# Transformer kernel in fp32: first expert's weights loaded during the mixer, used in the order 2, 3, 0, 1, and the residual joined half by half across three block boundaries

## The chip, the cores and the metric

One core of a Trainium2 chip runs the whole program. The metric is the device time of one execution in microseconds. All arithmetic is fp32; the dense products are made as three products of parts (fp32r high and low halves).

## The reference

A first block and a second block, on 256 tokens of width 1024:

```python
# first block
x = x + _mixer(x, ...)                # mLSTM, gated conv and attention branches, merged @ w_out
x = x + _expert_choice_ffn(x, ffn_norm_g, w_router, w_e_gate, w_e_up, w_e_down)
# second block, two layers
x = x + gmlp_mixer(rms_norm(x, a_norm[0]), ...)
x = x + swiglu(rms_norm(x, ffn_norm[0]), ffn_w_gu[0], ffn_w_down[0])
k, v = shared_kv(x, kv_norm, kv_w)
x = x + diff_attention(rms_norm(x, b_norm[0]), k, v, ...)
x = x + swiglu(rms_norm(x, ffn_norm[1]), ffn_w_gu[1], ffn_w_down[1])
return rms_norm(x, final_norm)
```

The expert layer has 16 experts, each with gate and up of 1024x1536 and down of 1536x1024. Each expert takes its top 32 tokens by a softmax over the router's logits, and adds its output, weighted, to those tokens.

## The kernel before

The program is six blocks of code in a row, each written by hand for the five engines and ended by a barrier of all: mixer, experts, gated block (gmlp), FFN (swiglu), attention (diff_attention), FFN. Order and waits are written out; there is no scheduler.

**Dense layers.** Weights come in granules through a ring (`Stream`): SP issues `load(g)` when the low half of granule g minus ring size is made; ACT copies a granule into a high half (`split_hi`, L148), DVE or GpSimd subtracts it to make the low half (`split_lo`, L158), and PE makes for each 128x128 block of tokens three matmuls of 512 columns (L170 to L172). The FFN has the same in its own helpers (L1987, L2000). The mixer has 82 granules of 512 KB or less in a ring of six slots, the rest granules of 1 MB in the six slots of `m.ring`. In the mixer a list `steps`, one entry per granule, puts the small work of the branches between the granules.

**Between blocks.** The residual `m.x` is tokens by width. A block's last sums are added to it by DVE (`add_to_x`, L1684, halves of 512 columns, one call for each half; in the FFN L2214). The next block begins with `turn_tokens` (L225): 16 transposes of 128x128 on PE into four banks of PSUM, two chunks of 128 columns to a bank; then ACT writes each chunk times the norm's gain as high part (`norm_hi_act`, L237), and DVE its low part (`norm_lo_dve`, L243). The first granule's matmuls wait for chunk after chunk. In attention both are done for two gains, `bq` and `kv` (L2321, L2472). The factor of the norm itself is made from `m.x` on ACT (`norm_act`, L201) and GpSimd (`norm_pool`), and applied later.

**Experts.** The weights of one expert are 8 units of gate and up (0 to 3 gate, 4 to 7 up; 128x3072, 1.5 MB) and a down matrix in two parts (1.5 and 4.5 MB). Units 0 to 3 live in `m.ring`, 4, 5 and the first down part in `m.ring2`, 6 and 7 in `m.mid`, which is the mixer's granule ring; the second down part lives in `m.e_ring`, and expert 1's units 0 and 1 in `m.spare`. PE counts `used` after each unit, and SP's loads for the next expert wait for it: unit i of expert 1 for i + 1 units used. Expert e makes 32 matmuls for a unit (L1505), a gather for the next expert (L1479), the down product (L1523) and a scatter (L1489). Before the first expert there is a chain: logits, softmax, transposes, four rounds of max and replace on DVE, rank (L1569), transposes of rank (L1473), gather; beside it PE runs `WARM` matmuls whose result nobody uses (L1470).

In the mixer SP loads expert 0's unit 0 once its granules up to `n_gran - 2` are issued and the branches a and c and the convolution are done, since their scratch lies in `m.ring`:

```python
if g == n_gran - 2:
    sp.wait_ge(yalo, A_HEADS); sp.wait_ge(yclo, C_HEADS // 2); sp.wait_ge(conv_step, 4 * B_TAPS)
    load_expert(sp, m, I, 0, 0)
```

## Time and profile before

| | us |
|---|---|
| three runs | 1537.8, 1538.79, 1539.15 (median 1538.79) |
| profiled execution | 1538.38 |
| its span | 1536.6 |
| PE busy | 1353.2 (88%) |
| DVE, ACT, GpSimd busy | 528.4, 481.2, 197.9 |
| DMA moved | 446.83 MB, mean 291 GB/s |

The execution's own time is 1.8 us more than the span from its first to its last instruction. Each character of a line of slices stands for 38.4 us. The blocks lie, by PE's first matmul in each, at 0 (mixer), 280.7 (experts), 942.9 (gated block), 1035.1 (FFN), 1224.2 (attention), 1342.1 (second FFN).

### The profile page before, as it was taken

What the parts mean: (1) busy time and instruction counts of PE and PEld (TensorE: products, weight loads), DVE (VectorE), ACT (ScalarE), POOL (GpSimd) and SP (SyncE); (2) the same over time, 40 slices, a digit from 0 to 9 for tenths busy, and PEclk for the clock granted to TensorE, in tenths of its full rate; (3) what the DMA queues carried; (4) which work ended last, traced back from release to release, by engine and by line L of the source; (5) the groups of instructions that cost most, each with busy time, mean ns of one, the idle gap of its engine ahead of it and who ended that gap; (6) DMA issues with size and microseconds to landing.
All of it is one profiled execution on the core that took longest, in us unless ns stands there. A gap on an engine that the chain in (4) does not pass through costs nothing. (4 is left out here: it accounts for less than half of the span.)

```text
span 1536.6 us, 18612 instructions
## 1 busy us (share of the span) xinstructions
PE 1353.2 (88%) x7520; PEld 893.2 (58%) x7520; DVE 528.4 (34%) x899; ACT 481.2 (31%) x739; POOL 197.9 (13%) x128
## 2 busy tenths in 40 slices
PE   8999999997777877767777877999999999899998
PEld 7888888542232323222223332878888778788886
DVE  5997777310000000000000001735333526653334
ACT  6766653300000000000000001635444457554443
POOL 0020000000000000000000000362322182122221
PEclk9999999988788888787788779999999999999999
DMA  7664348999999999999999999836565454265640
GB/s 249 188 184 124 110 150 325 407 430 433 433 434 428 433 434 431 433 434 436 430 429 436 431 433 420 312 120 213 171 200 184 157 199 136 91 212 172 201 160 28
DMA packets 111089, 446.83 MB, mean 291 GB/s; under 512 B 7864, under 2 KB 60472, under 8 KB 97600
## 3 DMA queue, kind: packets, MB, share of 16 engines
q1 hardware_dynamic: 110464, 445.46, 75.0%
q10 hardware_dynamic: 576, 0.71, 0.1%
q8 instruction: 32, 0.52, 0.1%
q14 instruction: 17, 0.14, 0.0%
HBM read 445.10 MB, written 1.05 MB: 290 GB/s over the span
## 5 line engine op out<-in xcount | busy, mean ns | idle before, releaser
L1505 PE MATMUL ps<-sb_ring,sb_consts 128*32 128x384 f32 x1520 | 166.6, 593 | 81.3 <-DMA sb_ring<-w_e_up 57.6
L170 PE MATMUL ps<-net_whi,sb_xhi 128*128 128x512 f32 x480 | 189.8, 395 | 1.5 <-DVE sb_xlo L2472 1.0
L172 PE MATMUL ps<-net_whi,sb_xlo 128*128 128x512 f32 x480 | 187.1, 390 | 0.0
L171 PE MATMUL ps<-net_wlo,sb_xhi 128*128 128x512 f32 x480 | 187.0, 389 | 0.0
L1505 PEld LDWEIGHTS ps<-sb_ring,sb_consts 128*32 128x32 f32 x1520 | 52.1, 128 | 191.5 <-issue 89.7
L1595 DVE TENSOR_TENSOR sb_sg<-ps,sb_sg 128x384 f32<-128x384 f32 x16 | 8.9, 558 | 383.7 <-PE ps L1505 383.7
L1987 ACT ACTIVATE net_whi<-sb_ring 128x2048 fp32r<-128x2048 f32 x64 | 122.1, 1915 | 58.4 <-PE ps L172 55.4
L2000 DVE TENSOR_TENSOR net_wlo<-sb_ring,net_whi 128x2048 fp32r<-128x2048 f32 x46 | 107.1, 2332 | 58.2 <-ACT net_whi L1987 58.2
L1523 PE MATMUL ps<-sb_e_ring,sb_hT 128*32 128x512 f32 x540 | 98.0, 732 | 29.5 <-DMA sb_e_ring<-w_e_down 29.5
L2000 POOL TENSOR_TENSOR net_wlo<-sb_ring,net_whi 128x2048 fp32r<-128x2048 f32 x18 | 83.7, 4648 | 215.6 <-ACT net_whi L1987 215.6
L170 PE MATMUL ps<-mix_whi,sb_xhi 128*128 128x512 f32 (+2 forms) x272 | 108.4, 398 | 0.6 <-DVE mix_wlo L158 0.6
L172 PE MATMUL ps<-mix_whi,sb_xlo 128*128 128x512 f32 (+2 forms) x272 | 104.5, 384 | 0.0
L171 PE MATMUL ps<-mix_wlo,sb_xhi 128*128 128x512 f32 (+2 forms) x272 | 104.4, 384 | 0.0
L170 PEld LDWEIGHTS ps<-net_whi,sb_xhi 128*128 128x128 f32 x480 | 90.2, 188 | 21.3 <-issue 2.6
L172 PEld LDWEIGHTS ps<-net_whi,sb_xlo 128*128 128x128 f32 x480 | 90.1, 188 | 19.1
L158 DVE TENSOR_TENSOR mix_wlo<-sb_mid,mix_whi 128x1024 fp32r<-128x1024 f32 (+2 forms) x82 | 94.5, 1165 | 18.9 <-ACT mix_whi L148 18.4
L171 PEld LDWEIGHTS ps<-net_wlo,sb_xhi 128*128 128x128 f32 x480 | 90.2, 188 | 17.8
L1446 ACT ACTIVATE sb_consts<-ps 128x256 f32<-128x256 f32 x15 | 5.8, 384 | 286.5 <-PE ps L1515 286.5
L1505 PE MATMUL ps<-sb_mid,sb_consts 128*32 128x384 f32 x496 | 58.5, 627 | 33.1 <-DMA sb_mid<-w_e_up 33.1
L148 ACT ACTIVATE mix_whi<-sb_mid 128x1024 fp32r<-128x1024 f32 (+2 forms) x82 | 80.8, 1023 | 17.6 <-PE ps L172 15.5
L1523 PEld LDWEIGHTS ps<-sb_e_ring,sb_hT 128*32 128x32 f32 x540 | 23.5, 126 | 107.7 <-issue 59.4
L1616 POOL COPY sb_hotgs<-sb_xs 128x256 f32 (+1 forms) x16 | 6.4, 400 | 618.2 <-PE ps L1515 600.1
(364 smaller groups left out, 2036.1 us busy)
## 6 DMA issues: line engine op xcount, KB each, us to landing
sb_ring<-w_e_gate SPq DMA_DIRECT2D x28, 3072.0 KB, 38.9
sb_e_ring<-w_e_down SPq DMA_DIRECT2D x15, 4608.0 KB, 36.3
sb_ring<-ffn_w_gu SPq DMA_DIRECT2D x88, 512.0 KB, 4.7
sb_ring<-w_e_up SPq DMA_DIRECT2D x14, 3072.0 KB, 38.5
sb_mid<-w_e_up SPq DMA_DIRECT2D x13, 3072.0 KB, 39.2
sb_ring<-w_e_down SPq DMA_DIRECT2D x15, 1536.0 KB, 33.9
sb_ring<-ffn_w_down SPq DMA_DIRECT2D x22, 1024.0 KB, 4.9
sb_mid<-w_in SPq DMA_DIRECT2D x40, 512.0 KB, 3.7
```

Source lines behind the costliest of these rows:

```text
L148: act.activation(self.hi[:, g % self.hi_bufs, 0:n], self.ring[:, g % self.slots, 0:n], ACT.Copy).then_inc(self.hi_ready, 1)
L158: eng.tensor_tensor(self.lo[:, g % self.lo_bufs, 0:n], self.ring[:, g % self.slots, 0:n], self.hi[:, g % self.hi_bufs, 0:n].bitcast(F32), ...
L170: pe.matmul(out, hi, whi, start=start, stop=False)
L171: pe.matmul(out, hi, wlo, start=False, stop=False)
L172: return pe.matmul(out, lo, whi, start=False, stop=stop)
L1446: act.activation(gs, ps[:, UP, 0:SEQ], ACT.Copy).then_inc(gs_ready, 1)
L1505: mm = pe.matmul(ps[j * CAP:(j + 1) * CAP, GATE if i < 4 else UP, 0:FJ], xgs[:, k, :], rows[:, q * E_FF + j * FJ:q * E_FF + (j + 1) * FJ], ...
L1523: mm = pe.matmul(ps[j * CAP:(j + 1) * CAP, DOWN[h], :], hT[:, b, j * CAP:(j + 1) * CAP], down_rows(m, o)[:, h * BANK:(h + 1) * BANK], star ...
L1595: dve.tensor_tensor(hs[:, :], ps[:, UP, 0:FJ], sg[:, :], ALU.mult).then_inc(h_ready, 1)
L1616: pool.tensor_copy(hotgs[:, :, :, :], hotg[:, :, bass.ds(e, 1), :].to_broadcast([P, T, J, CAP])).then_inc(hotgs_ready, 1)
L1987: act.activation(st.hi[:, g % st.hi_bufs, 0:n], st.ring[:, g % st.slots, 0:n], ACT.Copy).then_inc(st.hi_ready, 1)
L2000: eng.tensor_tensor(st.lo[:, g % st.hi_bufs, 0:n], st.ring[:, g % st.slots, 0:n], st.hi[:, g % st.hi_bufs, 0:n].bitcast(F32), ALU.subtract ...
```

## The change

Experts:
- `EARLY_AT` lists the granules 69, 72, 75 and 78 (of 82). Behind the load of each, SP loads one of expert 0's units 0 to 3. Ahead of the first it waits for the same data as before and for `qrope_ready`, and loads the small table `c_late` (before, the first load of the experts' block).
- The mixer's buffers for high and low halves are placed so that `m.e_ring` and `m.spare` are not under anything that lives after the last matmul; the second down part of expert 0 and the spare pair are loaded by SP in the mixer's block, once all granules are used.
- `TURN0 = (2, 3, 0, 1)` is the order in which PE uses the gate units of expert 0. SP loads expert 1's unit 2 after one unit used, unit 3 after two; the rest wait as before.
- `WARM` is 3 in place of 4.

Boundaries (gated block to FFN, FFN to attention, attention to FFN). Semaphores `x_half`, `hi_ready` and `lo_ready` now live across blocks.
- The former block adds the first 512 columns to `m.x`, turns them (`LEAD`, 8 transposes) and makes their high and low parts.
- The latter block begins with the matmuls of chunks 0 and 1, while DVE (`finish`) adds the second 512 columns; then PE turns them (`REST`, 8 transposes).
- In the gated block the 8 transposes stand ahead of the second granule of `go1`, with 24 matmuls behind them. In the FFN `last_downs` orders the last sums so that those of the first half end first, with 12 matmuls behind the transposes. In attention they stand behind the last matmul.
- The second weight granule of FFN and attention is split in the new block, before the chunks 4 to 7.

```diff
-WARM = 4
+TURN0 = (2, 3, 0, 1)
+WARM = 3
...
+        EARLY_AT = [n_gran - 13, n_gran - 10, n_gran - 7, n_gran - 4]
...
-                if g == n_gran - 2:
-                    sp.wait_ge(yalo, A_HEADS)
-                    sp.wait_ge(yclo, C_HEADS // 2)
-                    sp.wait_ge(conv_step, 4 * B_TAPS)
-                    load_expert(sp, m, I, 0, 0)
-            for i in range(1, RING + 2):
+                if g in EARLY_AT:
+                    if g == EARLY_AT[0]:
+                        sp.wait_ge(yalo, A_HEADS)
+                        sp.wait_ge(yclo, C_HEADS // 2)
+                        sp.wait_ge(conv_step, 4 * B_TAPS)
+                        sp.wait_ge(qrope_ready, 1)
+                        sp.dma_start(m.rows[:, 0:CAP], I["c_late"][:, 3 * P:]).then_inc(m.late_in, 16)
+                    load_expert(sp, m, I, 0, EARLY_AT.index(g))
+            for i in range(RING, RING + 2):
...
+            sp.wait_ge(st.used, n_gran)
+            load_down(sp, m, I, 0, 1)
+            load_pair(sp, m, I, 1, 0, True)
...
-            sp.dma_start(late[:, :], I["c_late"][:, 3 * P:]).then_inc(late_in, 16)
-            load_down(sp, m, I, 0, 1)
-            load_pair(sp, m, I, 1, 0, True)
             sp.sem_clear(m.mixer_sems)
-            for i in range(2, NS):
+            for n, i in enumerate(TURN0[0:2]):
+                sp.wait_ge(used, n + 1)
+                load_expert(sp, m, I, 1, i)
+            for i in range(RING, NS):
                 load(1, i)
...
-            turn_tokens(pe, m, m.x, NB)
-
             def gate_up(b, it, js=(0, 1)):
...
                         if b == 0:
-                            pe.wait_ge(xlo_ready, c + 1)
+                            if c == 2:
+                                pe.wait_ge(m.x_half, 2 * use - 4)
+                                turn_tokens(pe, m, m.x, NB, REST)
+                            pe.wait_ge(m.lo_ready, base + c + 1)
...
+            def last_downs():
+
+                weights_ready(FN - 2, 0)
+                one_sum(FN - 2, 0, 0)
+                one_sum(FN - 2, 1, 0)
+                turn(FN - 1, 0)
+                one_sum(FN - 2, 0, 1)
+                weights_ready(FN - 1, 0)
+                for t in range(T):
+                    one_sum(FN - 1, t, 0).then_inc(sums_ready, 1)
+                one_sum(FN - 2, 1, 1).then_inc(st.used, 1)
+                pe.wait_ge(m.x_half, use)
+                turn_tokens(pe, m, m.x, [4, 5, 6, 7], LEAD)
+                one_sum(FN - 1, 0, 1)
+                one_sum(FN - 1, 1, 1).then_inc(st.used, 1)
...
-            norm_lo_dve(dve, m, use, NB, m.xhi, m.xlo, gain, xhi_ready, xlo_ready, 0)
-            for i in range(1, 2 + look):
+            finish(dve)
+            w_lo(dve, 1, 0)
+            norm_lo_dve(dve, m, use, NB, m.xhi, m.xlo, gain, m.hi_ready, m.lo_ready, base, range(4, DC))
+            for i in range(2, 2 + look):
...
+            st.split_hi(act, first + 1)
+            st.split_hi(act, first + look)
+            for b in (2, 3, 0, 1):
...
             for f in tail:
                 granule(*f)
+            pe.wait_ge(m.x_half, use + 1)
+            turn_tokens(pe, m, m.x, [0, 1, 2, 3], LEAD)
```

The SP queue at the end of the mixer and the start of the experts, before (L1303 loads one unit, L1329 the first down part, L1331 the second, L1312 a pair of units):

```order
L139 DMA sb_mid<-w_a_out 128x2x512 [waits mix_lo_dve] x4
L139 DMA sb_mid<-w_b_out 128x2x512 [waits mix_lo_dve] x4
L139 DMA sb_mid<-w_out 128x2x512 [waits mix_lo_dve] x7
L1303 DMA sb_ring<-w_e_gate 128x3072 [waits conv_step,yclo,yalo]
L139 DMA sb_mid<-w_out 128x2x512 [waits mix_lo_dve]
L1303 DMA sb_ring<-w_e_gate 128x3072 x3
L1303 DMA sb_ring<-w_e_up 128x3072 [waits yblo]
L1303 DMA sb_ring<-w_e_up 128x3072 [waits merged_ready]
L1329 DMA sb_ring<-w_e_down 128x3072
L1303 DMA sb_mid<-w_e_up 128x3072 [waits mix_lo_dve] x2
L272 UNCONDITIONAL_BRANCH
L1398 UNCONDITIONAL_BRANCH [waits barrier_Pool_Activation_PE_DVE_SP_release]
```

The same place with the change:

```order
L568 DMA sb_rows<-c_late 128x32 [waits conv_step,qrope_ready,yclo,yalo]
L1309 DMA sb_ring<-w_e_gate 128x3072
L139 DMA sb_mid<-w_b_out 128x2x512 [waits mix_lo_dve] x3
L1309 DMA sb_ring<-w_e_gate 128x3072
L139 DMA sb_mid<-w_b_out 128x2x512 [waits mix_lo_dve]
L139 DMA sb_mid<-w_out 128x2x512 [waits mix_lo_dve] x2
...
L1335 DMA sb_ring<-w_e_down 128x3072
L1309 DMA sb_mid<-w_e_up 128x3072 [waits mix_lo_dve] x2
L1337 DMA sb_e_ring<-w_e_down 128x9216 [waits mix_used]
L1318 DMA sb_spare<-w_e_gate 128x6144
L272 UNCONDITIONAL_BRANCH
L1403 UNCONDITIONAL_BRANCH [waits barrier_Pool_Activation_PE_DVE_SP_release]
```

The four gate units moved from behind w_out to between the granules of w_b_out and w_out, and the second down part and the pair from behind the barrier to ahead of it.

PE at the end of attention, before (the semaphore that is printed as `bvar_ready` is the number that `xlo_ready` has in this block):

```order
L170 MATMUL ps<-net_whi,sb_d_yhi 128x512
L171 MATMUL ps<-net_wlo,sb_d_yhi 128x512
L172 MATMUL ps<-net_whi,sb_d_ylo 128x512
L2238 UNCONDITIONAL_BRANCH
L2113 UNCONDITIONAL_BRANCH [waits barrier_Pool_Activation_PE_DVE_SP_release]
L225 MATMUL ps<-sb_consts,sb_x 128x128 x16
L170 MATMUL ps<-net_whi,sb_xhi 128x512 [waits bvar_ready,net_lo_dve]
```

And with the change:

```order
L172 MATMUL ps<-net_whi,sb_d_ylo 128x512
L225 MATMUL ps<-sb_consts,sb_x 128x128 [waits x_half]
L225 MATMUL ps<-sb_consts,sb_x 128x128 x7
L2286 UNCONDITIONAL_BRANCH
L2128 UNCONDITIONAL_BRANCH [waits barrier_Pool_Activation_PE_DVE_SP_release]
L170 MATMUL ps<-net_whi,sb_xhi 128x512 [waits lo_ready,net_lo_dve]
```

Half of the transposes moved ahead of the barrier, behind the last matmul; the other half stands 12 matmuls into the next block.

## Rows read from the trace of the kernel before

**Rows 1.** The page, part 2: 40 slices of 38.4 us.

```profile
GB/s 249 188 184 124 110 150 325 407 430 433 433 434 428 433 434 431 433 434 436 430 429 436 431 433 420 312 120 213 171 200 184 157 199 136 91 212 172 201 160 28
```

**Rows 2.** Windows of 10 us: busy time of PE, PEld, DVE, ACT, POOL; PEclk, DMA share, GB/s.

```profile
210.00:220.00 10.00, 9.80 (x49) 7.91 (x48) 5.65 (x8) 4.75 (x8) 1.97 (x2) 1.00 0.56 169
240.00:250.00 10.00, 10.00 (x49) 8.12 (x48) 9.23 (x14) 3.36 (x7) 0.00 (x0) 1.00 0.77 250
280.00:290.00 10.00, 9.68 (x24) 3.96 (x23) 5.83 (x20) 6.16 (x7) 0.00 (x0) 0.83 1.00 399
```

**Rows 3.** SP's timeline, 202 to 319: start us, us, engine, line, what.

```profile
217.05 10.79 SPq L139 DMA_DIRECT2D sb_mid<-w_b_out  x4
...
244.79 0.39 SPq L1303 DMA_DIRECT2D sb_ring<-w_e_gate  x1
...
261.73 1.46 SPq L1303 DMA_DIRECT2D sb_mid<-w_e_up  x2
...
281.53 0.42 SPq L1312 DMA_DIRECT2D sb_spare<-w_e_gate  x1
300.63 1.62 SPq L1303 DMA_DIRECT2D sb_ring<-w_e_gate  x2
```

**Rows 4.** DMA issues, whole run: KB each, median us to landing.

```profile
sb_spare<-w_e_gate SPq DMA_DIRECT2D x1, 3072.0 KB, 23.4
...
sb_mid<-w_b_out SPq DMA_DIRECT2D x4, 512.0 KB, 3.6
```

**Rows 5.** Timelines of PE and DVE, 271 to 303.

```profile
271.01 1.03 PE L938 MATMUL ps<-sb_consts,sb_x 128*128 128x128 f32 x8
271.80 0.48 PE L170 MATMUL ps<-mix_whi,sb_xhi 128*128 128x512 f32 x1
...
274.64 1.86 PE L952 MATMUL ps<-sb_wr,sb_xs 128*128 128x16 f32 x16
...
280.73 1.92 PE L1460 MATMUL ps<-sb_x,sb_consts 128*128 128x512 f32 x2 [0.32 <-PEq L272]
...
286.21 3.60 PE L1470 MATMUL ps<-sb_x,sb_consts 128*128 128x512 f32 x8
...
295.12 7.37 PE L1505 MATMUL ps<-sb_ring,sb_consts 128*32 128x384 f32 x69 [0.59 <-DVE sb_consts L1582]
...
288.12 0.41 DVE L1569 TENSOR_TENSOR sb_xs<-sb_xs 16x256 f32<-16x256 f32 x1
```

**Rows 6.** Timelines at the boundary from the gated block to the FFN.

```profile
1035.09 1.94 PE L225 MATMUL ps<-sb_consts,sb_x 128*128 128x128 f32 x16 [1.63 <-PEq L1690]
1037.25 0.47 PE L170 MATMUL ps<-net_whi,sb_xhi 128*128 128x512 f32 x1 [0.23 <-DVE sb_xlo L243]
...
1033.49 1.29 DVE L1684 TENSOR_TENSOR sb_x<-ps,sb_x 128x512 f32<-128x512 f32 x2 [9.59 <-PE ps L172]
1036.62 3.23 DVE L243 SCALAR_TENSOR_TENSOR sb_xlo<-ps,sb_cols,sb_xhi 128x256 fp32r<-128x256 f32 x8 [1.84 <-ACT sb_xhi L237]
...
1035.75 3.03 ACT L237 ACTIVATE sb_xhi<-ps,sb_cols 128x256 fp32r<-128x256 f32 x8 [11.16 <-PE ps L225]
```

**Rows 7.** Timelines at the boundary from the first FFN to attention.

```profile
1224.17 1.94 PE L225 MATMUL ps<-sb_consts,sb_x 128*128 128x128 f32 x16 [1.62 <-PEq L1942]
1227.07 0.47 PE L170 MATMUL ps<-net_whi,sb_xhi 128*128 128x512 f32 x1 [0.96 <-DVE sb_xlo L2472]
...
1232.72 0.21 DVE L2479 CUSTOM_DVE_ANT_0 sb_mid<-sb_mid 128x64 f32<-128x64 f32 x1
...
1232.86 4.63 DVE L2479 CUSTOM_DVE_ANT_0 sb_mid<-sb_mid 128x64 f32<-128x64 f32 x1
...
1237.53 0.20 ACT L2326 ACTIVATE sb_lam<-sb_lam 128x2 f32<-128x2 f32 x1 [1.56 <-DVE sb_lam L2479]
...
1232.67 4.73 POOL L158 TENSOR_TENSOR net_wlo<-sb_ring,net_whi 128x2048 fp32r<-128x2048 f32 x1 [37.07 <-ACT net_whi L148]
```

**Rows 8.** Line L908: duration ns min/median/max, first and last start us.

```profile
L908 PE MATMUL ps<-sb_consts,sb_ring x8: 270/272/273, 209.2 to 210.0; 128*128 128x128 f32 x8
```

More of the change, by code:

```diff
@@ L217, in norm_pool_tile, with turn_tokens @@
     pool.tensor_tensor(m.rstd[:, t:t + 1], m.meansq[:, t:t + 1], m.half[:, 0:1], ALU.pow).then_inc(m.rstd_ready, 1)
-def turn_tokens(pe, m, src, banks):
-    for b in range(DC // 2):
+def turn_tokens(pe, m, src, banks, some=range(DC // 2)):
+    for b in some:
         for cc in range(2):
@@ L2129, in gate_up, with weights_ready, one_sum, down @@
                     mm.then_inc(st.used, 1)
-            def down(b, it):
+            def weights_ready(b, it):
+                lo_done(pe, down_index(b), it)
+                pe.wait_ge(alo_ready, shift(it, BLOCKS) + (b + 1))
+            def one_sum(b, t, h):
                 i = down_index(b)
-                lo_done(pe, i, it)
-                pe.wait_ge(alo_ready, shift(it, BLOCKS) + (b + 1))
                 whi, wlo = [x[:, (g0 + i) % st.hi_bufs, :].rearrange("p (k n) -> p k n", n=D) for x in (st.hi, st.lo)]
                 hi, lo = (zhi, zlo) if b == FN - 1 else (ahi, alo)
+                hs = slice(h * BANK, (h + 1) * BANK)
+                out = ps[:, ACC[2 * t + h], :]
+                for k in range(FC):
+                    at_, al_ = hi[:, k, t * P:(t + 1) * P], lo[:, k, t * P:(t + 1) * P]
+                    for n, (a, w) in enumerate(((at_, whi), (at_, wlo), (al_, whi))):
+                        mm = pe.matmul(out, a, w[:, k, hs], start=b == 0 and k == 0 and n == 0, stop=True, skip_group_check=True)
+                return mm
+            def down(b, it):
+                weights_ready(b, it)
                 for t in range(T):
@@ L2140, in down @@
                     for h in range(2):
-                        hs = slice(h * BANK, (h + 1) * BANK)
-                        for k in range(FC):
-                            at_, al_ = hi[:, k, t * P:(t + 1) * P], lo[:, k, t * P:(t + 1) * P]
-                            out = ps[:, ACC[2 * t + h], :]
-                            for n, (a, w) in enumerate(((at_, whi), (at_, wlo), (al_, whi))):
-                                mm = pe.matmul(out, a, w[:, k, hs], start=b == 0 and k == 0 and n == 0, stop=True, skip_group_check=True)
+                        mm = one_sum(b, t, h)
                         if b == FN - 1 and 2 * t + h < 3:
@@ L2203, in _ @@
             part(FN - 1, 0)
-            for g in range(g0 + n_gran, min(g0 + n_gran + look, len(st.pieces))):
-                if st.lows[g][0] is st.lo_dve:
-                    st.split_lo(dve, g)
-            for t in range(T):
+            if not final:
+                st.split_lo(dve, g0 + n_gran)
+                for t in range(T):
+                    dve.wait_ge(sums_ready, t + 1)
+                    ins = dve.tensor_tensor(m.x[:, t, 0:BANK], ps[:, ACC[2 * t], :], m.x[:, t, 0:BANK], ALU.add)
+                ins.then_inc(m.x_half, 1)
+                norm_lo_dve(dve, m, use + 1, [4, 5, 6, 7], m.xhi, m.xlo, col(m, "bq"), m.hi_ready, m.lo_ready, base + DC, range(4))
+            for t in range(T) if final else ():
                 for h in range(2):
```

110 lines of the change are left out of this document (71 added, 39 removed).

## The prediction

> **What bounds the kernel now.** I read the page first, then the windows, then single lines of the SP queue and of PE. The page's line of GB/s [rows 1] shows three parts: until slice 5 the DMA engines move 110 to 250 GB/s, from about 250 us to about 955 us they move 407 to 436 GB/s without a gap, and after that 28 to 213 again. The middle part is the experts: 16 times three matrices of 1024x1536 fp32 are 302 MB, and it is bound by transfer. The windows [rows 2] date its start: 250 GB/s at a busy share of 0.77 in 240:250, while in 210:220 the share is 0.56. Before and after it PE is busy nearly all the time and sets the pace, so there every microsecond taken from PE's own stream counts, and in the middle only what makes the last expert byte land sooner.
>
> **Early loads.** One unit (a quarter of gate or up, 128x3072 fp32) is 1.573 MB; at 432 GB/s it takes 3.64 us. Before, SP issues unit 0 at 244.79 and units 1 to 3 behind the last mixer granule; units 4, 5 and the first down part follow, units 6 and 7 at 261.73, and at the start of the experts' block the second down part (three units) and, at 281.53, the spare pair [rows 3]. The spare pair lands 23.4 us after its issue [rows 4], at 304.9; the first load that waits for PE (expert 1, unit 2) is issued at 300.63 [rows 3]. So the queue never runs dry: behind 304.9 come only transfers that are already queued, and the end of the experts is 304.9 plus the rest of the bytes by the rate.
>
> After the change units 0 to 3 are issued ahead of and among the granules of w_b_out and w_out, the first shortly before 217 [rows 3]. I work out when the queue is dry:
> - The four units need 14.6 us of all engines. Between 215 and 250 the share left free is about 0.4 of 35 us (0.44 in 210:220, 0.23 in 240:250, where unit 0 takes some 0.4 already [rows 2]), 14 to 16 us in all. What spills over falls into the idle time below. Taken: landed by 249.
> - Units 4 to 7 and the first down part keep their waits on the mixer's own data, the last at 261.73, so they are in by about 270, and the engines then idle. A 512 KB granule lands 3.6 us after its issue [rows 4], 1.2 of it at 432 GB/s: up to 2.4 us are a fixed part.
> - The second down part and the spare pair now wait for the last mixer matmul, which ends at about 274.8 (the router's product starts at 274.64 [rows 5]), not for the block's end at 280.7. With 1.6 us of fixed part their 7.86 MB begin at 276.4; at 432 GB/s they are in at 294.6, at the 399 GB/s that 280:290 shows now [rows 2] at 296.1.
> - The first load that waits for PE now needs only the first unit used. PE starts the first expert at 295.12 [rows 5] and reaches three units used at 300.63, 1.84 us each. One idle matmul less (3.60 us for eight passes, 0.90 us for one call [rows 5]) lets rank be turned sooner: DVE has it at 288.53, PE leaves the idle matmuls at 289.8 [rows 5]. So 0.9 us earlier: start 294.2, first unit used 296.1, and with 1.6 to 2.0 us of fixed part bytes flow again at 297.9. The second such load comes 1.8 us later, the third at about 302.3 while two units occupy the queue until 305: from there it never dries.
>
> Gain: 304.9 - 297.9 = 7.0; I take **-6.9 us**. Ends: 8.9 if only the drain at 296.0 counts, 4.0 if the idle matmul gives nothing (0.9), the drain runs at 370 GB/s and the first units at the lower clock take 1 us more. The loss from unit 2 and 3 being used before 0 and 1 is nothing: all four have long landed. PE is in no danger of becoming the bound: it waits for a DMA in each expert.
>
> **Joined boundaries.** At each of the three, 16 transposes stand between the last dense matmul and the next. Eight in a running stream cost 0.87 us (L938 from 271.01 until the next dense matmul at 271.80, and 0.08 by which that matmul starts slower [rows 5]). All 16 are still made, so the joining only saves waits.
> - *Gated block to first FFN.* Now: PE idle 1.63, transposes 1.94, wait 0.23: 3.80 us from the last dense matmul to the next [rows 6]. The 1.63 is DVE's two additions (1.29) and 0.3 of barrier; a barrier with nothing to wait for costs 0.32, as between mixer and experts [rows 5]. Then: 0.32 + 2 x 0.87 = 2.06. The other addition runs beside 12 matmuls (2.72 us), the second half's high and low parts beside another 12. **-1.7 us.**
> - *FFN to attention.* Now 1.62 + 1.94 + 0.96 = 4.5 us [rows 7]; DVE's low parts are late because ACT makes two gains of each chunk. Then 2.06, plus 0.2 because the last block's low half is wanted one sum earlier: -2.2. Against that, ACT now reaches the fourth weight granule 10.6 us after the first dense matmul (behind the exponential at 1237.53 [rows 7]). It will have one more granule to split first (+1.9), four halves fewer (-1.4), start 2.2 us later against PE, and not wait 1.56 for DVE's reduction: 11.7. Its own 1.9 and GpSimd's 4.7 [rows 7] give 18.3; PE comes after 72 matmuls and 8 transposes, at 17.3, a wait of 1.0 (now, by the same sum, 17.2 against 16.3). With what the pieces may be off I count +0.3. **-1.9 us.**
> - *Attention to second FFN.* Today it is a copy of the first (3.80). Then the first half's 8 transposes stand at the very end of the block with nothing behind them, and the block cannot end before their high and low parts are made: ACT starts 0.67 after the transposes, DVE 1.53, and four low parts take 1.62 [rows 6], so the barrier opens 3.16 + 0.30 after their start and 0.87 of transposes still follow: 4.4 us. **+0.6 us.**
>
> Sum: -6.9 - 1.7 - 1.9 + 0.6 = **-9.9 us**. The profiled execution took 1538.38 us (span 1536.6), 0.4 below the median shown, 1538.79. So 1528.5 against the profile's own time and 1528.9 against the median; I take 1528.6.
>
> **A rule weighed.** In attention a DVE reduction of 128x64 elements takes 4.63 us where its twin just before takes 0.21; it starts at 1232.86, and a GpSimd subtraction runs from 1232.67 to 1237.40 [rows 7]. The chain above lets it start after that GpSimd work, hence short. The Trainium skill (SBUF — State Buffer, "Who interferes with whom") says that a DVE instruction with two SBUF inputs and a GpSimd one that reads SBUF exclude each other for the whole instruction. By that rule the 4.63 goes and the sum stands; the trace agrees, since the reduction ends at 1237.49, 0.1 us after GpSimd. If the duration were the instruction's own, ACT's exponential and the fourth granule would come 3.5 us later: the second rival.
>
> **The rivals.**
> 1. *The barrier is dear by itself.* If the 1.63 were mostly the barrier, not DVE's additions, both gains shrink by 1.3 and the third boundary costs 1.3 more: boundaries +0.8 in place of -3.0, time 1532.4. Against it: 0.32 between mixer and experts. 0.12.
> 2. *The reduction is slow on its own*: 1528.6 + 3.5 = 1532.1. For it: no row shows it without GpSimd beside it. Against: its twin. 0.08.
> 3. *The experts gain only the lower end*, 4.0: 1531.5. 0.12.
> 4. *Slower: the mixer's own granules come late.* SP's queue is in order; each of four 1.5 MB units stands ahead of 512 KB granules, and SP now waits before 217.05 for data that it waited for at 244.79 [rows 3]. Those waits are over: PE's L908, which needs the same, runs at 209.2 [rows 8]. For the lateness: a ring of six slots lets SP issue a granule about four ahead of its split, 10.8 us by w_b_out's pace [rows 3], against 3.6 [rows 4] and 3.6 for the unit ahead. It decides from the point where a unit takes over 7 us, below 220 GB/s; then up to 4 x 3.6 us reach PE: 1528.6 + 14.4 = 1543.0. 0.04.
> 5. *The early bytes change nothing* because something else stops the queue after 297: only the boundaries are left, 1535.6. 0.03.
>
> **The numbers.** The forecast has 0.61. The range holds it and rivals 1 to 3: low end 8.9 + 4.2 us below, 1525.3; high end 1532.9. What lies outside is rivals 4 and 5 and tails. 0.2% (3.1 us) is about what a measurement of this kernel can tell from no change; the three runs shown span 0.09%. Hence faster 0.93, within it 0.03, slower 0.04.
>
> **What would show it.** SP: four unit loads between 213 and 242, the spare pair issued at 275 and landed by 297, the first waiting load at about 296. Windows: over 300 GB/s in 210:250, a dip near 270:276, then 430. PE starts the first expert at about 294.2; the last expert ends 6.9 us sooner. Gaps between dense matmuls at the three boundaries: 0.3 + 0.9, 0.3 + 0.9, about 3.5 + 0.9. No 4.63 at the reduction. It would be wrong if the barrier alone showed over 1 us, if ACT waited for mixer weights between 215 and 262, or if DMA went idle after 300.

## The result

| | before | with the change |
|---|---|---|
| median of five executions, us | 1538.79 (1537.69 to 1539.98) | 1532.09 (1528.51 to 1532.19) |
| ratio, 95% interval | | 0.9962 (0.9951 to 0.9973) |
| profiled execution, span | 1538.38, 1536.6 | 1528.51, 1526.6 |

The kernel is faster, by 0.4%, but the executions do not agree on by how much. The profiled one took 1528.51, as forecast; the other four took 1531.94 to 1532.19. By the ratio the change is worth 5.8 us (1532.94), by the medians 6.7, where 10.2 was forecast; 1532.94 is just past the upper end of the stated range, 1532.9. The profile after is therefore read twice: for what it confirms, and for what it does not show.

### The profile page after: what moved, and what is told of

Read it like the earlier page. It is cut to its first block and busy times, and to the rows that moved or that the text cites. A ratio compares the mean times of both kernels' runs of the same rounds, so it can differ in the third digit from the quotient of the medians.

```text
span 1526.6 us, 18609 instructions
## 1 busy us (share of the span) xinstructions
PE 1349.4 (88%) x7518; PEld 893.7 (59%) x7518; DVE 524.7 (34%) x899; ACT 481.2 (32%) x739; POOL 197.0 (13%) x128
## 5 line engine op out<-in xcount | busy, mean ns | idle before, releaser
L170 PE MATMUL ps<-mix_whi,mix_xhi 128*128 128x512 f32 (+2 forms) x272 | 108.5, 399 | 0.6 <-DVE mix_wlo L158 0.6
L172 PE MATMUL ps<-mix_whi,mix_xlo 128*128 128x512 f32 (+2 forms) x272 | 104.6, 385 | 0.0
L171 PE MATMUL ps<-mix_wlo,mix_xhi 128*128 128x512 f32 (+2 forms) x272 | 104.4, 384 | 0.0
L1484 PEld LDWEIGHTS ps<-sb_hot,sb_xn 128*128 128x128 f32 x512 | 71.7, 227 | 24.2 <-issue 21.4
```

Source lines behind the costliest of these rows:

```text
L170: pe.matmul(out, hi, whi, start=start, stop=False)
L171: pe.matmul(out, hi, wlo, start=False, stop=False)
L172: return pe.matmul(out, lo, whi, start=False, stop=stop)
L1484: mm = pe.matmul(ps[:, UP, SEQ + c * CAP:SEQ + (c + 1) * CAP], xn[:, c, t, :], hot0[:, t, :], start=t == 0, stop=t == T - 1)
```

## The profile after, against the forecast

In the page of the changed kernel the fast DMA starts a slice earlier than in [rows 1]:

```profile
GB/s 252 195 179 125 111 197 389 332 434 431 436 432 427 435 433 433 432 433 433 432 430 435 432 433 420 333 122 210 183 201 184 154 208 125 91 213 180 201 155 28
```

SP's timeline of the changed kernel (start us, us, engine, line, what), for [rows 3]:

```profile
213.63 0.43 SPq L1309 DMA_DIRECT2D sb_ring<-w_e_gate  x1
...
238.55 0.47 SPq L1309 DMA_DIRECT2D sb_ring<-w_e_gate  x1
...
274.77 0.33 SPq L1337 DMA_DIRECT2D sb_e_ring<-w_e_down  x1
275.14 0.72 SPq L1318 DMA_DIRECT2D sb_spare<-w_e_gate  x1
296.82 2.16 SPq L1309 DMA_DIRECT2D sb_ring<-w_e_gate  x2
```

PE's timeline of the same kernel, for [rows 5] and the tail of the last expert, whose first matmul stood at 942.92 before:

```profile
280.66 2.05 PE L1465 MATMUL ps<-sb_x,sb_consts 128*128 128x512 f32 x2 [0.32 <-PEq L272]
...
289.79 3.73 PE L1484 MATMUL ps<-sb_hot,sb_xn 128*128 128x32 f32 x32 [0.77 <-DVE sb_hot L1580]
294.11 4.16 PE L1510 MATMUL ps<-sb_ring,sb_consts 128*32 128x384 f32 x28 [0.59 <-DVE sb_consts L1587]
...
936.02 0.41 PE L1806 MATMUL ps<-sb_consts,sb_hotgs 128*128 128x128 f32 x2 [1.01 <-PEq L1359]
```

The dated steps of the forecast are there: units between 213 and 239, the pair at 275.1, the first waiting load at 296.8 (forecast: about 296), the first expert at 294.1, the last expert 6.9 us sooner. The three boundaries, PE again, for [rows 6, 7]:

```profile
1027.91 0.47 PE L170 MATMUL ps<-net_whi,sb_xhi 128*128 128x512 f32 x1 [0.47 <-PEq L1698]
...
1030.76 1.04 PE L225 MATMUL ps<-sb_consts,sb_x 128*128 128x128 f32 x8
...
1215.61 0.47 PE L170 MATMUL ps<-net_whi,sb_xhi 128*128 128x512 f32 x1 [0.48 <-PEq L1954]
...
1329.94 1.09 PE L225 MATMUL ps<-sb_consts,sb_x 128*128 128x128 f32 x8
1333.64 0.47 PE L170 MATMUL ps<-net_whi,sb_xhi 128*128 128x512 f32 x1 [2.60 <-PEq L2286]
```

The wait at the barrier is 0.47 at the first two in place of 1.63 and 1.62, and 2.60 at the third, where nothing stands behind the transposes. By the first transposes behind a later granule (L2194 of the changed kernel, L2155 before: 1045.26 against 1053.99, 1350.96 against 1360.99) and those of attention (1250.18 against 1260.74), the boundaries gave 1.8, 1.8 and -0.5. DVE's reduction is short, for [rows 7]:

```profile
1225.41 0.22 DVE L2538 CUSTOM_DVE_ANT_0 sb_mid<-sb_mid 128x64 f32<-128x64 f32 x1
...
1225.55 0.22 DVE L2538 CUSTOM_DVE_ANT_0 sb_mid<-sb_mid 128x64 f32<-128x64 f32 x1
```

So the pair of profiles adds up to 10.0 us. The experiments ask why the ratio has little more than half of it.

## The experiments

Every run below gives one profile more. Their landmarks fall into groups that agree to 0.1 or 0.2 us, which makes one table of them (us; all of it read from PE's and SP's timelines):

- *start*: first transposes of the mixer's branches (L814 before, L819 with the change);
- *mixer*: from there to the experts' first matmul;
- *chain*: from that to the first expert's first matmul; *load*: SP's first waiting load;
- *rest*: from that load to the tail of the last expert; *experts*: from the experts' first matmul to that tail;
- *third*: from the last transposes for a head in attention to the first turn in the second FFN.

| kernel | start | mixer | chain | load | rest | experts | third |
|---|---|---|---|---|---|---|---|
| before, as shown | 27.88 | 252.85 | 14.39 | 300.63 | 642.3 | 662.2 | 25.1 |
| c4_before | 26.45 | 252.86 | 14.33 | 299.12 | 640.2 | 660.0 | 25.1 |
| b2_boundaries_only | 26.42 | 252.86 | 14.69 | 299.63 | 641.5 | 661.9 | 27.0 |
| c1_placement | 28.78 | 254.23 | 13.60 | 302.11 | 640.6 | 659.7 | 25.1 |
| the change | 26.41 | 254.25 | 13.45 | 296.82 | 639.2 | 655.4 | 25.6 |
| a1_repeat | 26.52 | 254.14 | 15.75 | 299.26 | 639.1 | 657.7 | 27.3 |
| e2_again | 28.09 | 254.20 | 15.62 | 300.76 | 639.8 | 658.3 | 27.3 |
| a2_two_early | 26.43 | 254.21 | 13.46 | 296.81 | 639.2 | 655.4 | 25.6 |
| a3_in_order | 26.24 | 254.20 | 15.58 | 301.97 | 639.6 | 661.1 | 25.6 |
| a4_none_early | 26.35 | 254.12 | 13.03 | 296.36 | 641.3 | 657.2 | 27.2 |
| b1_experts_only | 26.57 | 254.24 | 15.82 | 299.48 | 639.2 | 657.9 | 25.2 |
| b3_third_undone | 26.19 | 254.27 | 13.03 | 296.34 | 639.4 | 655.3 | 25.1 |
| d4_third_again | 28.07 | 254.22 | 15.61 | 300.75 | 639.3 | 657.8 | 25.2 |
| b4_warm4 | 26.15 | 254.28 | 13.68 | 296.96 | 640.8 | 657.4 | 25.6 |
| d1_third_warm4 | 26.41 | 254.11 | 17.19 | 300.56 | 640.2 | 660.2 | 25.1 |
| c2_swap | 26.52 | 254.60 | 15.82 | 299.79 | 639.4 | 658.1 | 25.1 |
| c3_order | 26.45 | 254.10 | 15.71 | 299.10 | 639.3 | 657.9 | 25.1 |
| d2_old_places | 26.45 | 252.83 | 15.80 | 297.91 | 639.9 | 658.5 | 25.1 |
| d3_cover | 28.52 | 254.23 | 13.00 | 298.60 | 639.2 | 655.0 | 27.8 |
| e1_cover_two | 26.40 | 254.21 | 15.56 | 299.01 | 639.4 | 657.8 | 25.6 |

In the tables of times, "before beside it" is the median of the kernel before, run beside that group of runs, with the number of its executions; "same" repeats the line above. An idle call is one of the `WARM` matmuls, or in d3 and e1 one such matmul at the end of attention.

**The change again, and parts of its experts' half.** No edit in the first; then two units early, order 0 to 3, and no unit early:

> The changed kernel again, for the spread: its five executions were 1528.5 once and 1531.9 to 1532.2 four times, and the profile is of the first. Theory A: the four were longer for a reason in the program that the profiled one escaped (two clusters 3.6 us apart); then this run shows both clusters again, and if its profile falls in the longer one, one place of the trace is 3.6 us later than the row of the first profile. Theory B: it was a drift of that chip; then all executions here lie within 1.5 us of each other, near 1528.5 or near 1532.

> The changed kernel with two of the four gate units early (behind granules 69 and 72) and two behind the last mixer granule. By my sum the queue of the former end is dry at 304.9 - 2 x 3.64 = 297.6, as late as the first waiting load brings bytes again (297.9), so theory 1 (the restart is the limit): same as the change within 0.4 us. Theory 2 (the early units delay the mixer's granules in most executions, the fourth rival): 1.8 to 3.6 us shorter than the change where that is in the longer cluster. Theory 3 (bytes early count one for one): 7.3 us longer.

> The changed kernel with gate units used in the order 0, 1, 2, 3; unit 2 of expert 1 is then loaded after three units used, not one. Theory 1 (dry queue until the first waiting load): 2 x 1.84 = 3.7 us longer than the change, the first waiting load at 300.5 in place of 296.8. Rival (the queue is not what bounds there): same within 0.5.

> The changed kernel with the four gate units where they were before (unit 0 behind the last granule but one, 1 to 3 behind the last). By my sum the engines then have 14.6 us more to move behind 250 and are busy without a gap until 304.9, as before the change, so the whole 6.9 us of the experts' term go: 6.9 longer than the change. Rival (half of the term is from the second down part and the spare pair being issued 6 us earlier): 3 to 4 longer.

```diff
a2_two_early
-        EARLY_AT = [n_gran - 13, n_gran - 10, n_gran - 7, n_gran - 4]
+        EARLY_AT = [n_gran - 13, n_gran - 10]
-            for i in range(RING, RING + 2):
+            for i in range(2, RING + 2):
a3_in_order
-TURN0 = (2, 3, 0, 1)
+TURN0 = (0, 1, 2, 3)
-            for n, i in enumerate(TURN0[0:2]):
-                sp.wait_ge(used, n + 1)
+            for n, i in enumerate(TURN0[2:4]):
+                sp.wait_ge(used, n + 3)
a4_none_early
-        EARLY_AT = [n_gran - 13, n_gran - 10, n_gran - 7, n_gran - 4]
+        EARLY_AT = [n_gran - 2]
-            for i in range(RING, RING + 2):
+            for i in range(1, RING + 2):
```

| | median, us (executions) | before beside it | ratio, 95% |
|---|---|---|---|
| a1_repeat | 1531.82 (8: 1529.6 to 1534.1) | 1537.24 (24) | 0.9965 (0.9954 to 0.9975) |
| a2_two_early | 1529.84 (5) | same | 0.9963 (0.9949 to 0.9976) |
| a3_in_order | 1533.85 (11) | same | 0.9983 (0.9974 to 0.9992) |
| a4_none_early | 1534.23 (11) | same | 0.9982 (0.9973 to 0.9991) |

The repeat spreads over 4.5 us, without the two clusters of the first five executions, but a place in the program is behind the spread: the span of its profile is 4.0 us longer than the first, and the time is lost at two places. The first is the chain ahead of the first expert. Windows of the changed kernel's first profile (busy time of PE, PEld, DVE, ACT, POOL; PEclk, DMA share, GB/s):

```profile
280.00:282.00 2.00, 1.68 (x6) 0.74 (x5) 0.43 (x3) 0.91 (x5) 0.00 (x0) 0.66 0.85 369
...
286.00:293.00 7.00, 6.24 (x38) 4.38 (x37) 4.04 (x12) 1.27 (x1) 0.00 (x0) 1.00 1.01 435
293.00:294.00 1.00, 0.52 (x5) 0.41 (x4) 0.37 (x2) 0.00 (x0) 0.00 (x0) 1.00 1.14 492
294.00:298.00 4.00, 3.89 (x28) 1.35 (x32) 1.25 (x3) 0.00 (x0) 0.57 (x2) 0.57 0.32 87
298.00:300.00 2.00, 2.00 (x28) 0.78 (x24) 0.00 (x0) 0.00 (x0) 0.00 (x0) 1.00 0.69 258
```

The same windows of a1_repeat:

```profile
280.00:282.00 2.00, 1.44 (x6) 0.54 (x5) 0.43 (x3) 0.91 (x5) 0.00 (x0) 1.00 0.91 387
...
286.00:293.00 7.00, 6.23 (x31) 3.79 (x29) 3.98 (x11) 1.25 (x1) 0.00 (x0) 0.99 1.01 435
293.00:294.00 1.00, 1.00 (x7) 1.00 (x6) 0.00 (x0) 0.00 (x0) 0.00 (x0) 0.50 1.14 492
294.00:298.00 4.00, 3.41 (x21) 2.28 (x24) 1.62 (x3) 0.00 (x0) 0.38 (x2) 0.50 0.12 49
298.00:300.00 2.00, 2.00 (x16) 0.59 (x12) 0.00 (x0) 0.00 (x0) 0.19 (x2) 0.56 0.00 0
```

The six passes of L1465 (matmuls that start the block's sums, ahead of the idle calls), in the first profile, and then rows of the repeat's PE timeline:

```profile
282.94 3.29 PE L1465 MATMUL ps<-sb_x,sb_consts 128*128 128x512 f32 x6
```

```profile
282.85 4.36 PE L1465 MATMUL ps<-sb_x,sb_consts 128*128 128x512 f32 x6
...
290.77 5.05 PE L1484 MATMUL ps<-sb_hot,sb_xn 128*128 128x32 f32 x32 [0.77 <-DVE sb_hot L1580]
296.41 2.15 PE L1510 MATMUL ps<-sb_ring,sb_consts 128*32 128x384 f32 x12 [0.59 <-DVE sb_consts L1587]
...
938.40 0.41 PE L1806 MATMUL ps<-sb_consts,sb_hotgs 128*128 128x128 f32 x2 [1.01 <-PEq L1359]
```

The granted clock falls to its lower level (0.50) twice in both. In the first profile it is low from 280.6 to 284.0 (0.66 in 280:282) and again from 294.3 to 297.7, behind the gather (L1484). In the repeat it is first low from 282.7 to 286.1, beside the six passes of L1465, which take 4.36 us in place of 3.29, so that the gather starts 1.0 us later (290.77 against 289.79); and it is low again from 292.9 to 299.8, while the gather still runs (5.05 in place of 3.73, 1.3 us more). The first expert starts at 296.4 in place of 294.1, and the DMA engines stand idle in 298:300. These 2.3 us arrive whole in the last expert's end, 938.40 against 936.02. Column *rest* says why: in the twelve profiles of kernels that load early and use units 2 and 3 first with three idle calls it is 639.1 to 639.9, wherever the first waiting load falls. The queue is dry when that load comes; the chain on PE is now the bound. Of those profiles and a3 and a4, nine of fourteen have the late start (column *chain* 15.6 to 15.8), with a gather of 4.85 to 5.40 us, and five the early one (13.0 to 13.5), with a gather of 3.73; the three earliest (13.0, in a4, b3 and d3) have no first fall at all. The four profiles with the old loading and four idle calls have none (13.6 to 14.7); whether the change itself makes the late start likelier is not shown. The Trainium skill says (TensorE: Matmul & The Clock Gate, "What's actually happening") that "the default state is throttled, and activity releases the throttle"; the trace agrees in that the second fall comes in both profiles behind waits of PE for DVE (0.77 and 0.59 us ahead of 294.3, 0.77 ahead of 292.9).

Two early units do as well as four, as the sum said (experts 655.4 in both). In order costs 3.4 in column *experts* (661.1 against 657.7, both with the late start), near the 3.7 expected; in the medians it is 2.0. With no unit early, 6.9 were expected and 1.9 came (657.2 against 655.3 of b3_third_undone below, with the same chain). The stretch 300:305, in a4_none_early and then in the kernel before:

```profile
300.00:305.00 5.00, 5.00 (x68) 1.92 (x64) 0.00 (x0) 0.49 (x1) 0.00 (x0) 1.00 1.00 423
```

```profile
300.00:305.00 5.00, 5.00 (x68) 1.90 (x64) 0.00 (x0) 0.49 (x1) 0.00 (x0) 1.00 0.93 357
```

In a4 the engines are busy without a gap, so the queue sets the end again, but only 1.9 later than the chain on PE does. In 210:340 a4 moves 359 GB/s and b3 365: 0.8 MB apart, 1.8 us at 432 GB/s. Two things of the forecast's 304.9 do not hold. The spare pair lands at 302.4 in a4 (274.95 + 27.4), and the next load is issued 6 us ahead of that, at 296.36, so part of its bytes can be in by then; which bytes came first is not shown. And the kernel before is not at full rate at its own landing, 357 GB/s in 300:305 (352 in c4_before): a4 uses units 2 and 3 first, issues the first waiting load at 296.4 in place of 299.1 to 302.1, and has no such dip.

**Halves of the change.** b1 is the kernel before with the experts' half and its placement, b2 with the boundaries alone; b3 leaves the third boundary as before; b4 has four idle calls.

> The kernel before with the experts' half of the change alone (early loads, second down part and pair loaded in the mixer, order 2, 3, 0, 1, three idle matmuls). Theory S (the sum stands in the median too): 6.9 us shorter than the kernel before. Theory C (what the median lacks of 9.9 is the granted clock: the first expert starts at 294.1 in some executions and at 296.4 in others, the latter with the clock low from 293.0 to 299.6): the profile shows one of the two starts, and the median gain is 1 to 2.5 us smaller, 4.5 to 6.

> The kernel before with the three joined boundaries alone. Theory S: 3.0 us shorter in the median. Theory C: in a part of the executions the clock falls for some 3.3 us behind the idle of the third boundary (it did in two profiles of five) and costs 1.6 us, so the median gain lies at 1.4 to 2.5.

> The changed kernel with the boundary from attention to the second FFN as before the change (all 16 transposes behind the barrier). Theory S: 0.5 us shorter than the change. Theory C: no fall of the clock behind that boundary in the profile, and 0.5 + 0.8 to 0.5 + 1.6 us shorter in the median, 1.3 to 2.1.

> The changed kernel with four idle matmul calls again. Theory S: the first expert starts 0.9 us later and with it all that follows: 0.9 longer than the change. Theory W (the fourth call kept the clock up, and its loss gives the late start of 296.4): the start is at 295.0 in nearly every execution, and the median is 0.5 to 1.5 us shorter than the change.

```diff
b3_third_undone (attention's end; the second FFN's start is as before the change)
-            pe.wait_ge(m.x_half, use + 1)
-            turn_tokens(pe, m, m.x, [0, 1, 2, 3], LEAD)
...
-            norm_lo_dve(dve, m, use + 1, [0, 1, 2, 3], m.xhi, m.xlo, col(m, "ffn1"), m.hi_ready, m.lo_ready, base + 2 * DC, range(4))
+            add_to_x(dve, m, st, at, "o1", zb("o1"), 1, m.x_half)
b4_warm4
-WARM = 3
+WARM = 4
```

| | median, us (executions) | before beside it | ratio, 95% |
|---|---|---|---|
| b1_experts_only | 1533.71 (12) | 1537.19 (23) | 0.9976 (0.9968 to 0.9985) |
| b2_boundaries_only | 1535.14 (12) | same | 0.9986 (0.9977 to 0.9994) |
| b3_third_undone | 1528.70 (6) | same | 0.9951 (0.9936 to 0.9965) |
| b4_warm4 | 1530.39 (5) | same | 0.9959 (0.9945 to 0.9973) |

The experts' half gives 3.5 in the medians (6.9 forecast, 4.5 to 6 by the other theory of this run), the boundaries 2.1 (3.0 forecast); together they make 5.5, the change's 5.4. The table shows something that the first pair of profiles hid: *mixer* is 252.8 or 252.9 in the kernel before, b2, c4 and d2, and 254.1 to 254.6 wherever the mixer's buffers lie as in the experts' half. So in this half of the change something makes the mixer 1.4 us longer. In the first pair the experts began at the same time (280.73 and 280.66) only because the profile of before had lost 1.5 at its start.

**Placement, and the kernel before again.** c1 has nothing of the change but where five buffers of the mixer lie:

> The kernel before with nothing but the mixer's five buffers for high and low halves placed as the change places them; no load, order or boundary is changed. Theory M: the placement alone slows the mixer's dense matmuls, from 0.2241 us from one to the next in 60:120 to 0.2276 and in 240:275 from 0.2270 to 0.2311, and the stretch from the first transposes of the mixer (L814 of the kernel before, at 26.4 to 27.9) to the first matmul of the experts is 254.1 to 254.3 us in place of 252.85. In the time 0 to 1.4 us longer than before, as the experts' queue hides what comes before it only where it is not the bound. Rival (the added DMA traffic or the moved waits slow them): 252.85 and 0.2241 as before.

> The changed kernel with the third boundary as before, and the mixer's weight high halves and low halves with their places exchanged (high on the right side, low on the left). Theory M1 (a high half that lies far from the activations' parts is what costs): the cadence in 240:275 falls from 0.2311 to below 0.229 and the stretch is 0.7 us or more shorter than 254.25. Theory M2 (any split over both sides costs): 0.2311 and 254.25 again.

> The changed kernel with the third boundary as before, and on each side the order of the mixer's buffers turned round (left: y high, weight high; right: x high, x low, weight low). Theory M3 (the addresses within a side matter): another cadence than 0.2311 in 240:275 and another stretch than 254.25, by 0.3 us or more. Theory M2: the same.

> The kernel before, for a second profile of it. Theory C: in the profile shown, its first dense matmuls of the mixer come every 0.43 us until 14.6, which costs it 1.46 us and none of the nine profiles since; so here L814 is at 26.4 to 26.6, the first matmul of the experts at 279.3, and the whole 1.4 us shorter than 1538.38, near 1537.0. Where the late start of the first expert falls on this kernel (the clock low from 293 to 299.6), the first waiting load is at 302 and the last expert's end not later than 1.0, since the queue is not dry before 304. Rival: the profile shown is typical, 1538.4 again.

```diff
c1_placement
-        st.place_halves(ctx, nc, "mix")
+        st.hi, st.lo, xhi, xlo = m.mix_whi, m.mix_wlo, m.mix_xhi, m.mix_xlo
...
+                    m.mix_whi, m.mix_yahi = below("whi", [5, GRAN], "left"), below("yahi", [4, SEQ], "left")
+                    m.mix_wlo = below("wlo", [5, GRAN], "right")
+                    m.mix_xhi, m.mix_xlo = below("xhi", [DC, SEQ], "right"), below("xlo", [DC, SEQ], "right")
c2_swap (on b3_third_undone): whi and wlo change sides
c3_order (on b3_third_undone): left yahi, whi; right xhi, xlo, wlo
```

PE's timeline of c4_before, then of c1_placement:

```profile
11.57 0.39 PE L171 MATMUL ps<-mix_wlo,sb_xhi 128*128 128x512 f32 x1
11.80 0.40 PE L172 MATMUL ps<-mix_whi,sb_xlo 128*128 128x512 f32 x1
...
26.45 0.60 PE L814 MATMUL ps<-sb_consts,sb_ring 128*128 128x128 f32 x4
...
279.31 2.04 PE L1460 MATMUL ps<-sb_x,sb_consts 128*128 128x512 f32 x2 [0.32 <-PEq L272]
...
939.28 0.41 PE L1797 MATMUL ps<-sb_consts,sb_hotgs 128*128 128x128 f32 x2 [1.01 <-PEq L1353]
```

```profile
11.57 0.63 PE L171 MATMUL ps<-mix_wlo,mix_xhi 128*128 128x512 f32 x1
12.00 0.63 PE L172 MATMUL ps<-mix_whi,mix_xlo 128*128 128x512 f32 x1
...
28.78 0.60 PE L813 MATMUL ps<-sb_consts,sb_ring 128*128 128x128 f32 x4
...
283.01 1.10 PE L1459 MATMUL ps<-sb_x,sb_consts 128*128 128x512 f32 x2 [0.33 <-PEq L272]
```

| | median, us (executions) | before beside it | ratio, 95% |
|---|---|---|---|
| c1_placement | 1537.48 (10) | 1537.28 (23) | 1.0008 (0.9999 to 1.0018) |
| c2_swap | 1531.78 (8) | same | 0.9965 (0.9953 to 0.9978) |
| c3_order | 1529.97 (4) | same | 0.9955 (0.9939 to 0.9972) |
| c4_before | 1536.15 (10) | same | 0.9997 (0.9987 to 1.0007) |

Placement alone gives the longer mixer: 283.01 - 28.78 = 254.23 against 279.31 - 26.45 = 252.86. Worked from the timelines, the dense matmuls of 240:275 follow each other in 0.2273 us in c4 and 0.2311 us in c1 (means of some 130 spacings each). It is not the added traffic: a4, without early loads, has the same mixer. The Trainium skill (SBUF — State Buffer, "Who interferes with whom") has the rule that DMA never contends with a compute engine; the trace agrees, as the mixer is 254.12 us without the early loads and 254.25 with them. The swap made 254.60, the other order 254.10, so addresses matter, but which relation of them is open. The time of c1 alone could not have shown it: its ratio of 1.0008 (0.9999 to 1.0018) holds both no change and the 1.4 us, 0.0009.

c4 is the other half of the surprise. It is the kernel before, and 3.4 us shorter in its profile than the one on which the forecast was built: 1.4 come from the start (the first dense matmuls come 0.23 apart, where they came 0.43 apart until 14.6) and 2.2 from the experts (660.0 against 662.2), whose cause stays open. The slow start comes in five of twenty profiles, with and without the change.

**Filling idle time, and the old places.** d1 joins b3 and b4; d2 puts the mixer's buffers back and so loads the second down part and the pair at the start of the experts again; d3 and e1 put idle matmuls behind the leading transposes at the end of attention; d4 and e2 are repeats of b3 and of the change.

> The changed kernel with the third boundary as before and four idle matmul calls. Theory C (the start of the first expert falls as the clock does, whatever the number of idle calls): 0.9 longer than the same kernel with three calls, 1529.6. Theory W (four calls keep the late start away): the first expert starts within 14.5 us of the block's first matmul, and the median is 0.5 us or more shorter than with three calls.

> The changed kernel with the third boundary as before, the mixer's buffers placed as before the change, and so the second down part and the spare pair loaded at the start of the experts' block again. Theory M: the stretch from the mixer's first L814 transposes to the experts' first matmul is 252.85 again, not 254.25. Theory Q (the new bound is the dry queue, so the two loads may come 6 us later): they begin at 281.0, are in at 281.0 + 1.6 + 18.2 = 300.8, less 1.4 for the earlier mixer, 299.4, so the last expert's end (the tail's first matmul) is 657.5 to 659 behind the experts' first matmul, whichever start the first expert has; the whole within 1 us of the same kernel with the new places. Rival (what the change gains in the experts is from these two loads): 3 us or more longer.

> The changed kernel with five idle matmuls (m.ident by m.x, into a bank that nobody reads) behind the leading transposes at the end of attention, where PE sat idle for 2.60 us. Theory I (that idle time makes the clock fall 4 us later): no fall in the profile between 1335 and 1342, and the median 0.5 to 1 us below the change's 1531.8. Rival (the fall has another cause): the clock falls there in about half of the profiles as in the change, and the median is the same within 0.4.

> The changed kernel with the third boundary as before, again: its median was 1528.7 in six executions, 3.1 below the change where 1.2 is explained (0.5 of the boundary and a share of the 1.6 of the falling clock). Theory C: the rest is chance of the first expert's start; here the median lies at 1529.5 to 1531. Rival (the third boundary costs more than its trace shows): 1528.7 again within 0.4.

> As the kernel with five idle matmul calls at the end of attention, with two (a call took two passes, 0.89 us, so five lasted 4.46 us and held the barrier up 2.1 us; two last 1.8 of the 2.6 us idle). Theory I (the idle time makes the clock fall behind the third boundary): first dense matmul 3.70 us behind the leading transposes' start as in the change, no fall of the clock between 1335 and 1342, and a median 0.5 to 1 us below that of the changed kernel in this call. Rival: the same median within 0.4 and the fall in about half of the profiles.

> The changed kernel again, beside the one with two idle calls. Theory C: median 1531.4 to 1532.4 against 1537.2 of before, 5 to 6 shorter; mixer 254.25 us from its first L819 transposes to the experts' first matmul; the first expert's start at one of the three levels seen (13.0, 13.5 or 15.7 us behind the block's first matmul), and the last expert's end 639.1 to 639.6 us behind the first waiting load whichever it is.

```diff
d2_old_places (on b3_third_undone, with the mixer's buffers allocated as before)
-            sp.wait_ge(st.used, n_gran)
-            load_down(sp, m, I, 0, 1)
-            load_pair(sp, m, I, 1, 0, True)
...
+            load_down(sp, m, I, 0, 1)
+            load_pair(sp, m, I, 1, 0, True)
             sp.sem_clear(m.mixer_sems)
d3_cover (five calls), e1_cover_two (two)
             turn_tokens(pe, m, m.x, [0, 1, 2, 3], LEAD)
+            for _ in range(2):
+                pe.matmul(ps[:, 7, :], m.ident, m.x[:, 0, 0:BANK], start=True, stop=True)
```

| | median, us (executions) | before beside it | ratio, 95% |
|---|---|---|---|
| d1_third_warm4 | 1530.01 (6) | 1537.28 (17) | 0.9953 (0.9939 to 0.9967) |
| d2_old_places | 1530.39 (6) | same | 0.9961 (0.9947 to 0.9976) |
| d3_cover | 1532.41 (12) | same | 0.9970 (0.9962 to 0.9979) |
| d4_third_again | 1529.71 (6) | same | 0.9952 (0.9938 to 0.9966) |
| e1_cover_two | 1530.17 (5) | 1536.89 (8) | 0.9951 (0.9937 to 0.9966) |
| e2_again | 1531.83 (5) | same | 0.9964 (0.9950 to 0.9978) |

The second place where executions differ is the third boundary. Windows and then PE's timeline of e2_again:

```profile
1336.00:1339.00 3.00, 0.88 (x4) 0.79 (x5) 2.67 (x6) 1.68 (x3) 0.00 (x0) 1.00 0.04 6
1339.00:1342.00 3.00, 3.00 (x9) 2.31 (x8) 2.31 (x2) 0.92 (x1) 0.00 (x0) 0.53 0.94 301
```

```profile
1334.42 1.09 PE L225 MATMUL ps<-sb_consts,sb_x 128*128 128x128 f32 x8
1338.12 0.47 PE L170 MATMUL ps<-net_whi,sb_xhi 128*128 128x512 f32 x1 [2.61 <-PEq L2286]
1342.45 1.11 PE L225 MATMUL ps<-sb_consts,sb_x 128*128 128x128 f32 x8
```

The same of e1_cover_two:

```profile
1336.00:1339.00 3.00, 3.00 (x15) 2.45 (x16) 2.31 (x3) 1.70 (x1) 0.00 (x0) 1.00 0.74 222
1339.00:1342.00 3.00, 3.00 (x18) 2.60 (x17) 2.69 (x5) 2.64 (x5) 0.00 (x0) 1.00 0.61 184
```

```profile
1332.19 1.09 PE L225 MATMUL ps<-sb_consts,sb_x 128*128 128x128 f32 x8
1333.12 1.88 PE L2515 MATMUL ps<-sb_x,sb_consts 128*128 128x512 f32 x4
1335.89 0.47 PE L170 MATMUL ps<-net_whi,sb_xhi 128*128 128x512 f32 x1 [0.89 <-PEq L2286]
```

Behind 2.61 us idle the clock falls to its lower level (0.53 in 1339:1342; the fall is at 1339.2, 1.1 us into the dense matmuls), and the twelve dense matmuls ahead of the next transposes take 4.33 us in place of 2.83. Where the third boundary is joined it happens in four of eight profiles, where it is as before (1.64 us idle) in none of ten, and where idle matmuls fill the gap in none of two. So the idle time is the likely cause; two profiles with the gap filled are few to show it by themselves. The two calls leave the boundary as long as it was (3.70 from transposes to dense matmul) and the median is 1.7 below the change beside it; with so few executions the intervals overlap. The five calls were mis-sized: each call is two passes, they lasted 4.46 us and held up the barrier, and the median came 0.6 above that of a1 where 0.5 to 1 below was expected.

d2 settles the placement: mixer 252.83, and the experts 658.5 with the late start, 0.7 more than with the new places (657.8 in d4). What the later loads lose and the old places win is the same within 0.7, so the move of those two loads into the mixer, for which the buffers were moved, buys nothing that its price does not take. d1 shows that a fourth idle call does not keep the late start away (chain 17.19, the longest seen). Against b4 (13.68) that leaves the effect of the number of calls open.

## Why the forecast missed

By its own steps:

- **Early loads, dates.** The loads, the start of the first expert and its first waiting load (294.1 and 296.8 for 294.2 and about 296) came as written, in the profile on which they were read, and order and number of early units did what the sum said (a2, a3). "Over 300 GB/s in 210:250" was too much for the first half: 272 and 248 in 210:220 and 220:230, then 410 and 389. What the early units are worth did not come as written: "So the queue never runs dry" and the landing at 304.9 made all 6.9 hang on them, and taking them back cost 1.9. In a4 the pair landed at 302.4, with the loads behind it already in the queue, and the kernel before ran at 357 GB/s in 300:305.
- **Early loads, size.** The base was one profile. Its 662.2 for the experts are the most of the four profiles with the old loading (659.7 to 662.2, mean 660.9). And the new time has two levels, 655.0 to 655.4 and 657.7 to 658.3, four and seven of the eleven profiles with the experts' half, its order and places and three calls (a2, which times the same, counted in); their mean is 656.9. So the term is -4.0 in the mean, not -6.9: 1.3 of the 2.9 are the base, 1.6 the late start. The step that failed is the one that made the first expert's start a fixed date: "So 0.9 us earlier: start 294.2". The prediction itself moved the bound from the queue to PE's chain, and did not ask what makes that chain vary.
- **Placement.** No term at all: the prediction gives the change's five placed buffers no cost, and no reason for that. They cost 1.4 us of PE in the mixer, where PE sets the pace.
- **Boundaries.** -1.7, -1.9 and +0.6 measured -1.8, -1.8 and +0.5. (The third's own terms, 3.16 + 0.30 + 0.87, make 4.33 and not 4.4, so +0.5.) In the third, the time for the 2.6 us of idle was right, and its effect on the granted clock, 1.6 us in about half of the executions, was not thought of.
- **The base.** 1528.6 was set against 1538.79 and a profile that had a slow start (1.5), which is not the change's to remove; the profile after did not have it, and that covered the mixer's loss. That the first pair of profiles gives 10.0 for a forecast of 9.9 is luck: an unusually long profile of before, and the early level of the first expert and no fall of the clock behind the third boundary in the one after.

The sum of the means (mixer, experts, two boundaries, the third, its clock) is +1.4 - 4.0 - 3.6 + 0.5 + 0.8 = -4.9; the three medians of the change say -5.1, -5.4 and -6.7. None of the rivals was this case; rival 3 (the experts gain only the lower end, 4.0) has its number, by another mechanism. The others fell: a barrier with nothing to wait for costs 0.47, the reduction is short, no granule of the mixer came late, and the early bytes counted.

The third boundary left as before (0.9951 and 0.9952) or filled with two idle calls (0.9951) is 1.7 to 3.1 us below the change in the medians (0.9962 to 0.9965), and run by run the intervals overlap. Taken together, the twelve executions of b3 and d4 have a mean of 1529.6 and the thirteen of a1 and e2 one of 1531.8, with the kernel before at 1536.9 to 1537.3 beside each; resampled, the difference of 2.2 has a 95% interval of 1.0 to 3.3. So the third boundary is better left as it was.

## What to carry to other kernels

Ask of every gain by an earlier transfer what will bound next, and how much that bound varies from one execution to the next: a wait that a full queue had covered becomes time as soon as the queue runs dry. A term worked out against one profile is worth that profile; a second profile of the unchanged kernel would have shown 3.4 us of difference. Where a change moves buffers, compare the spacing of the same instructions, before and after, in a stretch that the change does not otherwise touch.

## What was not expected of the hardware

- The same dense matmuls of fp32r halves follow each other 0.2311 us apart with one placement in SBUF and 0.2273 with another (240:275), and the swap of two buffers changes it again. Why is open.
- In five of twenty profiles the first dense matmuls of the program come 0.43 us apart until 14.6 to 16.1 us and then 0.23. The windows' granted clock reads 1.00 all the while, but in the traces its first entry, at full clock, stands exactly where the slow spacing ends in each of the five (14.6, 14.8, 14.8, 15.7, 16.1), and before or at the start of the first dense matmul, at 9.6 to 11.0, in the other fifteen; the 1.00 ahead of the first entry is therefore no reading. The Trainium skill (TensorE: Matmul & The Clock Gate, "What's actually happening") tells that the same kernel starts with a varying number of slow matmuls; the trace agrees.
- The granted clock falls within 1.4 us of the end of a gap of 2.6 us idle PE, behind attention, in four of eight profiles, so the cost (1.6 us) shows in the next block's dense matmuls and not in the gap.
